# HGRN's tile products in seven visits a group, with the joins of decays in one place

**Trace summary.** The page is one execution under the profiler, slowest core; times in us unless marked ns, Lnnn a source line. Parts: engine busy times, 40 slices in busy tenths (PEclk is TensorE's granted clock), DMA queues, the critical chain, the costliest instruction groups (busy, mean ns, idle before and its releaser), DMA issues.

```text
span 3003.1 us, 57464 instructions
## 1 busy us (share of the span) xinstructions
PE 2973.6 (99%) x22229; PEld 2827.9 (94%) x22229; DVE 1749.6 (58%) x3007; ACT 1351.9 (45%) x2651; POOL 941.3 (31%) x1086
## 2 busy tenths in 40 slices
PE   7999999999999999999999999999999999999999
PEld 5899999999999999999999999999999999998887
DVE  4646857568568576585784623344378455455554
ACT  6446455455554554555645543211253232234443
POOL 0024445246245353462453430000114343340110
PEclk9999999999999999999999999999999999999999
DMA  7723122122122221221222325442312322227652
GB/s 277 250 77 100 43 79 86 43 79 82 46 94 68 63 94 49 78 79 49 74 80 67 121 81 161 138 126 84 125 38 60 87 65 79 74 66 248 201 184 103
DMA packets 294016, 300.29 MB, mean 100 GB/s; under 512 B 13240, under 2 KB 254768, under 8 KB 293808
## 3 DMA queue, kind: packets, MB, share of 16 engines
q1 hardware_dynamic: 247968, 230.17, 24.7%
q10 hardware_dynamic: 45840, 67.27, 7.1%
HBM read 247.93 MB, written 49.46 MB: 99 GB/s over the span
## 4 chain that ended last, share of the span: by engine, by line
PE 94%; DMA 2%; DVE 1%; issue 0%; ACT 0%; DVEq 0%; ACTq 0%
PE bank L892 44%; PE bank L2484 15%; PE bank L2446 12%; PE bank L2495 9%; DMA small<-gate_scratch 2%; PE bank L950 1%; PE bank L962 1%; PE bank L1028 1%; PE bank L963 1%; PE bank L1057 1%; PE bank L964 1%; PE bank L928 1%; PE bank L1032 1%; PE bank L1066 1%; PE bank L935 1%; PE bank L899 1%
## 5 line engine op out<-in xcount | busy, mean ns | idle before, releaser
L892 PE MATMUL bank<-h_hi,w_hi 128*128 128x384 f32 x2496 | 863.5, 346 | 0.0
L892 PE MATMUL bank<-h_hi,w_lo 128*128 128x384 f32 x2496 | 835.7, 335 | 0.0
L892 PE MATMUL bank<-h_lo,w_hi 128*128 128x384 f32 x2496 | 834.9, 335 | 0.0
L892 PEld LDWEIGHTS bank<-h_hi,w_hi 128*128 128x128 f32 x2496 | 468.9, 188 | 12.7 <-issue 7.3
L892 PEld LDWEIGHTS bank<-h_lo,w_hi 128*128 128x128 f32 x2496 | 469.3, 188 | 0.6
L892 PEld LDWEIGHTS bank<-h_hi,w_lo 128*128 128x128 f32 x2496 | 468.5, 188 | 0.0
L2036 POOL TENSOR_TENSOR kq<-kq,fg 128x384 f32<-128x384 f32 x288 | 291.1, 1040 | 161.3 <-PE bank L1028 130.5
L1565 DVE SCALAR_TENSOR_TENSOR acc<-bank,taps,acc 128x372 f32<-128x372 f32 (+5 forms) x512 | 249.1, 507 | 68.0 <-ACT acc L1192 56.7
L1280 ACT ACTIVATE cumb<-cumb,tok_g 128x128 f32<-128x128 f32 x576 | 176.0, 389 | 71.2 <-POOL cumb L1997 71.2
L2446 PE MATMUL bank<-a_hi,v_hi 128*128 128x384 f32 x480 | 161.1, 336 | 1.9 <-DVE v_lo L2915 1.1
L1533 DVE TENSOR_TENSOR w_lo<-raw,w_hi 128x1024 fp32r<-128x1024 f32 x104 | 140.3, 1349 | 38.3 <-ACT w_hi L1173 38.3
(11 more groups left out here) (389 smaller groups left out, 6890.3 us busy)
## 6 DMA issues: line engine op xcount, KB each, us to landing
raw<-in_w_in SPq DMA_DIRECT2D x104, 512.0 KB, 4.2
raw<-in_ffn_w SPq DMA_DIRECT2D x78, 512.0 KB, 5.7
cumb<-cum_scratch SPq DMA_DIRECT2D x72, 512.0 KB, 6.1
ada_late<-in_ada_w SPq DMA_DIRECT2D x8, 2048.0 KB, 9.3
raw_d<-in_ffn_w SPq DMA_DIRECT2D x32, 512.0 KB, 5.4
small<-gate_scratch ACTq DMA_DIRECT2D x72, 192.0 KB, 2.4
hid_scratch<-small SPq DMA_DIRECT2D x20, 576.0 KB, 3.6
s_sum<-hid_scratch ACTq DMA_DIRECT2D x53, 192.0 KB, 3.6
```

Source lines behind the costliest of these rows:

```text
L892: last = pe.matmul(out, w[i][:, k, :], h[:, k, blk(hb)], start=(k == 0 and j == 0), stop=(k == KT - 1 and j == 2))
```

**Timings so far.**

| | before |
|---|---|
| time, median of 3 | 3005.78 us |
| the profiled execution's own time | 3004.95 us |
| its span | 3003.1 us |
| TensorE (PE) busy | 2973.6 us, 99% |
| VectorE (DVE) busy | 1749.6 us, 58% |
| ScalarE (ACT) busy | 1351.9 us, 45% |
| GpSimd (POOL) busy | 941.3 us, 31% |
| chain of work that ended last | PE 94% of the span, DMA 2%, DVE 1% |
| TensorE's granted clock, mean | 0.999 |

**Computes.**

```python
def _hgrn2_scan(q, log_f, k, v, s0):       # T = 128 + 1024 tokens, keys and values 128 wide
    b = jnp.cumsum(log_f..., axis=2)       # inside a chunk
    decay = jnp.exp(jnp.where(causal, b[:, :, :, None] - b[:, :, None, :], -jnp.inf))
    attn = jnp.einsum("bcihk,bcijhk,bcjhk->bcijh", qc, decay, kc)
    o_intra = jnp.einsum("bcijh,bcjhv->bcihv", attn, vc)
    contrib = jnp.einsum("bcjhk,bcjhv->bchkv", kc * jnp.exp(b[:, :, -1:] - b), vc)
    starts, s_fin = _carry_chunk_states(chunk_decay, contrib, s0)
    o_off = jnp.einsum("bcihk,bchkv->bcihv", qc * jnp.exp(b), starts)
...
proj = h @ lw["w_in"]                      # the large product
o_f, _ = _hgrn2_scan(q, log_f[:, :, 0], k[:, :, 0], v, ...)
o_b, _ = _hgrn2_scan(q[:, ::-1], log_f[:, ::-1, 1], k[:, ::-1, 1], v[:, ::-1], ...)
```

**Change tried.** The level products are made a whole level at a time, in seven visits of TensorE to them in a group; the first takes levels 0 and 1. A visit stands at a given place among the eight parts (`k`, three matmuls each) of a unit, counted over the slots, so most stand inside a unit. GpSimd goes through all raising in one list, and waits block by block for the product of that block. ScalarE gathers each block into a buffer of its own (three instead of two). VectorE's joins, before in slots 2, 4, 5 and 6, stand in slot 2 (level 1) and slot 3 (levels 2 to 7), ahead of the convolution of slot 3's unit. Merges and copies move to slots that fit.

```diff
-JOINS = {2: (1, 2), 4: (2, 3), 5: (3, 5), 6: (5, 8)}
+JOINS = {2: (1, 2), 3: (2, 8)}
...
-def steps_in(slot):
-    return [i for i in (2 * slot, 2 * slot + 1) if 0 <= i < NSTEP]
+BURSTS = {16: (0, 1), 31: (2,), 45: (3,), 58: (4,), 70: (5,), 82: (6,), 92: (7,)}
+KA_EARLY = {1: [(1, 0), (1, 1), (1, 2)], 2: [(2, 0)], 3: [(2, 1), (2, 2)], 4: [(3, 0), (3, 1)], 5: [(3, 2)],
+            6: [(4, 1), (4, 2)], 7: [(5, 0)], 8: [(5, 2)]}
+KA_LATE = {5: [(4, 0)], 7: [(5, 1)]}
+UPS = [(lv, b) for lv in range(1, LEVELS + 1) for b in ((0, 2, 1) if lv == LEVELS else range(NB))]
+MERGES = {2: (0, 1), 4: (2,), 5: (3,), 7: (4,), 9: (5,)}
+KEEPS = {10: [(6, 2)], 12: [(7, 1), (7, 2)]}
...
         ka = [sb("ka", [P, BW], F32, hgrn_scope), ktok[3]]
         hs_f = sb("hs_f", [P, NC - 1, P], F32, hgrn_scope)
+        ka.append(hs_f[:, 3:6, :].rearrange("p c n -> p (c n)"))
...
             for k in range(KT):
+                if between is not None and k > 0:
+                    levels_at(g, KT * between + k)
                 for j, (w, h) in enumerate(((w_hi, h_hi), (w_hi, h_lo), (w_lo, h_hi))):
...
+        def levels_at(g, at):
+            for lv in BURSTS.get(at, ()):
+                for b in range(NB):
+                    level_step(g, lv, b)
+        def level_step(g, lv, b):
+            i = step(lv, b)
+            if lv == 0:
+                pe.wait_ge(q_ready, g * 3 + 1)
+            elif lv <= IN_BLOCK:
+                pe.wait_ge(ka_ready.sem, ka_ready.at(g, i - NB + 1))
+            else:
+                raised(pe, g, lv - 1, b)
...
         def hgrn(g, k):
-            for i in steps_in(k):
...
+            levels_at(g, KT * (k + 1))
             for i in turns_in(k):
                 if i == 0:
-                    pe.wait_ge(up_ready.sem, up_ready.at(g, LEVELS * NB))
+                    pe.wait_ge(lv_ready.sem, lv_ready.at(g, NSTEP))
+                if i < 3:
+                    raised(pe, g, LEVELS, b)
...
-            if k == 4:
-                wait(up_ready, g, NB)
+            if k == 3:
+                raised(dve, g, 1, NB - 1)
...
-        def hgrn(g, k):
-            for i in steps_in(k):
+        def hgrn(g):
+            for lv, b in UPS:
+                wait(lv_ready, g, step(lv, b) + 1)
+                if lv == 1:
+                    pool.wait_ge(q_ready, g * 3 + 3)
+                else:
+                    raised(pool, g, lv - 1, b)
+                if lv in (2, 3):
+                    wait(decay_ok, g, {2: 1, 3: 2}[lv])
                 s = 1 << (lv - 1)
                 n = BW // (2 * s)
```

More of the change, by code:

```diff
@@ L63 @@
 Y_FIRST = 10
-ACT_ROUND, DVE_ROUND, DT_ACT, DT_DVE = 10, 99, 6, 16
-def level(i):
-    return i // NB, i % NB
-def steps_in(slot):
-    return [i for i in (2 * slot, 2 * slot + 1) if 0 <= i < NSTEP]
+ACT_ROUND, DVE_ROUND, DT_ACT, DT_DVE = 10, 101, 6, 16
+BURSTS = {16: (0, 1), 31: (2,), 45: (3,), 58: (4,), 70: (5,), 82: (6,), 92: (7,)}
[5 more added lines that the diff above has]
+KEEPS = {10: [(6, 2)], 12: [(7, 1), (7, 2)]}
 def turns_in(slot):
@@ L691, in mixers @@
     rstd_ok, y_final, y_stored, so_stored = sem("rstd_ok"), sem("y_final"), sem("y_stored"), sem("so_stored")
-    hs_loaded, decay_ok = sem("hs_loaded"), Count(sem("decay_ok"), 4)
-    up_ready = Count(sem("up_ready"), LEVELS * NB)
+    hs_loaded, decay_ok = sem("hs_loaded"), Count(sem("decay_ok"), 2)
+    up_ready = Count(sem("up_ready"), len(UPS))
     ka_ready = Count(sem("ka_ready"), IN_BLOCK * NB)
@@ L703, in mixers, with step, raised @@
     hrstd_ok, o_final, o_stored, soh_stored = sem("hrstd_ok"), sem("o_final"), sem("o_stored"), sem("soh_stored")
+    def step(lv, b):
+        return lv * NB + b
+    def raised(eng, g, lv, b):
+        eng.wait_ge(up_ready.sem, up_ready.at(g, UPS.index((lv, b)) + 1))
     def parts_at(k):
@@ L877, in _, with project @@
     def _(pe):
-        def project(g, t, b, hb, cols_n=P):
+        def project(g, t, b, hb, cols_n=P, between=None):
             i, _, n = tile(g, t)
@@ new lines, in levels_at @@
+        def levels_at(g, at):
[10 more added lines that the diff above has]
+                raised(pe, g, lv - 1, b)
+            if b == 0:
+                if lv == 1 or lv == 4:
+                    pe.wait_ge(ms_read, g * NB + (2 if lv == 1 else 3))
+                elif lv == 3 or lv == 5:
+                    pe.wait_ge(v_kept, g * NB + (2 if lv == 3 else 3))
+                elif lv > IN_BLOCK:
+                    pe.wait_ge(lv_merged.sem, lv_merged.at(g, 1 if lv == 6 else 5))
+            for j in range(CB):
+                c = b * CB + j
+                s = 1 << (lv - 1) if lv else 0
+                w = max(BS, s)
+                for t in range(P // w):
+                    rows = slice(w * t, w * (t + 1))
+                    out = lv_out(lv, b)[rows, j * w:(j + 1) * w]
+                    own = slice(c * P + w * t, c * P + w * (t + 1))
+                    other = slice(c * P + w * (t ^ 1), c * P + w * ((t ^ 1) + 1))
+                    if lv == 0:
+                        last = pe.matmul(out, k_sum[:, own], q_t[:, own], start=True, stop=True)
+                    elif lv <= IN_BLOCK:
+                        last = pe.matmul(out.rearrange("p (n two s) -> p n two s", two=2, s=s),
+                                         ka[b][:, j * P + w * t:j * P + w * (t + 1)],
+                                         pairs(1, 2, s, c * P + w * t, w), start=True, stop=True)
+                    else:
+                        last = pe.matmul(out, (kf_t, kb_t)[t % 2][:, own], (qf_t, qb_t)[t % 2][:, other],
+                                         start=True, stop=True)
+            last.then_inc(lv_ready.sem, 1)
@@ L1145, in _ @@
             for k in range(SLOTS):
-                project(g, 6 + k // NB, k % NB, b_tile(k)[1])
+                project(g, 6 + k // NB, k % NB, b_tile(k)[1], between=k)
                 if k == 0:
@@ L1153, in _ @@
         for k in range(8 * NB):
-            project(g, 6 + k // NB, k % NB, k % NB)
+            project(g, 6 + k // NB, k % NB, k % NB, between=k)
             if k == 0:
@@ L1303, in ssd_rstd, with gather_keys, hgrn_late @@
             act.activation(rstd, rstd, ACT.Exp, scale=-0.5).then_inc(rstd_ok, 1)
+        def gather_keys(g, lv, b):
+            if lv == 1:
+                act.wait_ge(q_ready, g * 3 + 3)
+            else:
+                raised(act, g, lv - 1, b)
+            s = 1 << (lv - 1)
+            act.activation(ka[b][:, :].rearrange("p (n two s) -> p n two s", two=2, s=s),
+                           pairs(0, 3, s, b * BW, BW), ACT.Copy).then_inc(ka_ready.sem, 1)
+        def hgrn_late(g, k):
+            for lv, b in KA_LATE.get(k, ()):
+                gather_keys(g, lv, b)
         def hgrn(g, k):
@@ L1311, in hgrn @@
                                   ).then_inc(hs_loaded, 16)
-            for i in steps_in(k):
[L1313 to L1328, removed]
+            for lv, b in KA_EARLY.get(k, ()):
+                gather_keys(g, lv, b)
+            for lv, b in KEEPS.get(k, ()):
+                wait(lv_ready, g, step(lv, b) + 1)
                 w = 1 << (lv - 1)
@@ L1460, in stage_b @@
                     conv_tanh(g, k - 1)
+                hgrn_late(g, k)
                 if k == 12:
@@ L1706, in hgrn @@
         def hgrn(g, k):
[L1707 to L1711, removed]
+            for lv in MERGES.get(k, ()):
+                wait(lv_ready, g, step(lv, NB - 1) + 1)
                 out = at_in[:, :].rearrange("p (c i) -> p c i", i=BS)
@@ L1729, in hgrn @@
                         dve.tensor_copy(at_chunks[rows, :, BS * t:BS * (t + 1)], out[rows])
-            if k in JOINS and k <= 4:
+            if k in JOINS:
                 join_decays(g, k)
@@ L1736, in hgrn @@
                     dve.wait_ge(hs_loaded, g * 32 + 32)
-                    wait(decay_ok, g, 4)
+                    wait(decay_ok, g, 2)
                 cs = range(b * CB, (b + 1) * CB)
@@ L1882, in _ @@
                 b_evac(g, k)
-                if k in JOINS and k > 4:
-                    join_decays(g, k)
                 if k == SLOTS - 1:
@@ L2046, in _ @@
                 ssd(g, k)
[L2047 to L2051, removed]
+            wait(silu_done, g, 0)
+            gather_taps(g + 1)
+            hgrn(g)
             for k in early:
@@ L2056, in _ @@
             ssd(g, k)
-        for k in range(SLOTS):
-            hgrn(g, k)
+        hgrn(g)
     last = [a_unit(G - 1, SLOTS + 8 * NB + i) for i in range(2)]
```

**Predicted.** TensorE, busy without a gap, was taken as the bound. Fewer visits were to gain 1.4 us a group, 11 us over eight, against about 0.1 us of waiting a group and little from VectorE: 2995 us, between 2987 and 3006 us.

**Outcome.** Slower: a run takes 0.59% more time than it did.

The changed kernel takes 3023.18 us (median of 4 runs, 3021.41 to 3026.62) against 3005.68 us (median of 4, 3005.28 to 3006.3). The ratio is 1.0059, with a 95% interval from 1.0046 to 1.0071: 17.5 us slower, where 11 us faster had been forecast.

What follows compares the result with a forecast made beforehand.

Steps and rivals of the forecast that it cites:

- about 0.35 us beside its steps: TensorE's visits to level products: entering and leaving, as the array drains and first weights load in the open, cost 0.35 us.
- save 1.4 us a group: TensorE's visits, per group: entering and leaving falls from 4.0 to 2.6 us, 11 us over eight groups.
- the 0.1 us a group forecast as waiting there: GpSimd's raising between visits: gaps of 8.8 down to 6.2 us against 5.6 to 6.4 us a level; the last is tight.
- I expect little of either on TensorE's path: VectorE: neither joins ahead of the convolutions' first unit nor slack lost to shorter slots should cost TensorE much; no size given.
- all on the path: TensorE: the whole gain from fewer visits, 1.4 us a group, was to shorten the kernel's time.
- The strongest way to the other side: Raising and gathering miss most visits, or late VectorE holds banks: six 0.5 us waits a group, 24 us, 3019 us; chance 0.10.

**Why the prediction was wrong.**

It forecast 2995 us, from 2987 to 3006 us; 3023 us came. The main cause is a row of short joins of decays on VectorE, stretched by GpSimd working beside it, that stood ahead of a convolution whose bank TensorE needs: it held TensorE for 2.6 us in six of the eight groups, and putting the joins back in four places took the kernel from 3023.2 to 3011.2 us.

Held: a visit of TensorE to the level products costs about 0.35 us beside its steps, and seven instead of twelve save 1.4 us a group. The last group, which has no convolutions in the stretch, became 1.4 us shorter (202.2 to 200.8 us), and with VectorE relieved of a quarter of its convolution the seven visits took 2996.1 us where the twelve took 3006.6 us. The Trainium skill says in "TensorEngine Tiling (Array Packing)", section "Key Properties", that changing the tiling mode drains the engine; the 0.35 us a visit, for going from 128x128 to 128x32 and back, agrees with that, without telling the drain from the rest. Held too: GpSimd's raising of levels 2 to 7, 5.1 to 6.5 us each, fits between visits; of the 0.1 us a group forecast as waiting there, none shows.

Failed: the step that put VectorE's part at nothing, "I expect little of either on TensorE's path". It read VectorE as 14.13 of 14.80 us busy in the convolutions before and took the rest for slack enough. With it failed the words that the visits' gain is "all on the path": that held in the last group alone. Two things followed.

The main cause, 12 us of the 17.5 where seven visits stand: the joins of levels 2 to 7 stood in one row between the end of level 1's raising and the convolution of the first unit. With the joins alone put back in four places the changed kernel took 3011.2 us instead of 3023.2 us, and on the kernel before, moving the joins alone took it from 3005.6 to 3028.3 us. The row is long because GpSimd raises level 2 beside it: five joins of 288 down to 18 elements took 5.1 us in group 0, 0.91 to 1.03 us each on average, whatever their size. With GpSimd held back behind the joins the same five took 1.5 us, the stalls fell from 16.9 to 1.7 us in all, and the kernel took 3013.2 us. The prediction never gave the joins a duration. Before, they averaged 0.23 to 0.55 us, spread over the slots, the shortest in a gap of GpSimd. The row ends at 304.0 us in group 0, the convolution at 306.5 us, and TensorE, due at that bank 2.6 us earlier, waits: 16.9 us in seven groups. Behind three of the seven stalls the granted clock fell to its lower level, at about 1.5 us each, which the forecast had not at all. VectorE's wait for level 1's raising sets when the row begins, but makes no stall by itself: with that wait kept (22.5 us of VectorE) and only one join ahead of the convolution, the stall was gone and the kernel took 3008.0 us.

The second cause is why even without that row the kernel is slower than before, 3011.2 us against 3005.6 us. From a group's first convolution to slot 11's unit, two banks go round between TensorE, ScalarE and VectorE. Before, TensorE filled that stretch of 34.5 us, and VectorE was nearly full beside it (behind the length the busy us of TensorE, its weight loads, VectorE, ScalarE and GpSimd):

```profile
299.90:334.70 34.80, 34.80 (x493) 32.70 (x493) 33.38 (x59) 15.13 (x28) 28.54 (x29) 1.00 0.12 35
```

Nothing waited (34.80 us of TensorE, 33.38 us of VectorE), so TensorE was called the bound. With seven visits TensorE needs 32.3 us for the stretch when VectorE is relieved; with the full convolution it lasted 34.4 us in one group and 34.7 in the next, and what TensorE saved turned into waits of 0.3 to 0.7 us at unit starts. What is left is where whole levels moved work out of that stretch: 0.6 us ahead of it and 0.4 us behind it. With a quarter of the convolution left out, the seven visits gained 10.5 us over the twelve, and the twelve gained nothing. So VectorE's load takes the gain. Yet VectorE is not without gaps there: it was busy 32.2 of the 34.4 us, and waited up to 0.65 us for ScalarE to hand over a unit. Visits now stand in some units and not in others, so that units started 4.2 to 5.2 us apart in that stretch with VectorE relieved, where before they stood 4.93 us apart. How much of the loss is VectorE's work and how much this uneven rhythm, no run separates.

One part of VectorE's work became longer, by the same stretching again: with the joins in four places, the three shortest took 0.77 to 0.81 us each where before they took 0.23 to 0.27 us, 1.6 us a group more on VectorE, now beside GpSimd's raising of a whole level. Of the 2.4 us of TensorE's waiting in group 1, 1.5 us stand at the unit starts behind them. With one join of 0.76 us moved ahead of the stretch, the waits in front of them fell by about as much, those behind them stayed, and the kernel took 3008.0 us, 3.3 us less. That without this stretching the seven visits would have gained is likely from these numbers, and shown by no run.

The strongest way to the other side, half a microsecond lost at six visits a group, named a late VectorE that holds banks and gave 3019 us, near what came; but it laid the loss at every visit, where most of it is one stall of 2.6 us at one unit. Its chance of 0.10 was too low with an engine 95% busy beside the path. How the 17.5 us are split depends on the order: seven visits first cost 5.6 us and the joins' place then 12.0 us; the joins' place first costs 22.7 us, and seven visits then give back 5.1 us (3028.3 to 3023.2 us).

Open: why the clock fell behind three stalls and not behind three others of the same length; and how the joins' 12 us divide into stall and dip over all runs. In the two traces the first key transposes of the last group stand at 1775.3 us and, with the joins in four places, at 1765.4 us, 9.9 us apart; three dips of about 1.5 us make 4.4 us of it. The stalls make the other 5.5 us, less than their 16.9 us, as behind them most of the small waits at unit starts are missing. Open too: whether seven visits gain at full load if GpSimd is kept away from the joins of slot 6.

**What to carry to other kernels.**

An engine without a gap is not the only bound where another is 95% busy beside it and two buffers tie them together: ask how long the other's round takes before counting a saving, and try it with the other engine made lighter. What is put in front of the first item of a tight stretch costs by how much it outlasts that item's arrival: one join was free there, six were not. So price such a row in the company in which it will run, not alone. A saving that moves work out of a stretch which another engine paces adds that work to the end.

**What the runs showed of the hardware.**

VectorE's short joins, which read two SBUF operands, lasted beside GpSimd's raising about as long as one of GpSimd's instructions (1.05 us on average), however small they were. The joins, grouped by form (busy us, mean ns of one; the last column is idle time ahead), in the changed kernel:

```profile
L1720 DVE TENSOR_TENSOR fg<-fg 128x288 f32<-128x288 f32 x8 | 7.9, 994 | 0.3
L1720 DVE TENSOR_TENSOR fg<-fg 128x36 f32<-128x36 f32 x8 | 7.3, 915 | 0.3
L1720 DVE TENSOR_TENSOR hdec<-fg 128x18 f32<-128x18 f32 x8 | 7.5, 934 | 0.3
```

and with GpSimd held back behind them:

```profile
L1720 DVE TENSOR_TENSOR fg<-fg 128x288 f32<-128x288 f32 x8 | 3.7, 459 | 0.3
L1720 DVE TENSOR_TENSOR fg<-fg 128x36 f32<-128x36 f32 x8 | 1.6, 197 | 0.3
L1720 DVE TENSOR_TENSOR hdec<-fg 128x18 f32<-128x18 f32 x8 | 1.4, 178 | 0.3
```

An 18-element join went from 178 to 934 ns. The convolution's four multiply-adds, which read one operand from a bank of PSUM, lasted the same with GpSimd and without: in the changed kernel 2.53 us from 308.37 on, while GpSimd stood idle (304.97 to 311.05), and 2.52 us from 334.69 on, inside its raising from 333.51 to 339.66. The Trainium skill says in "GPSIMD Engine Reference", section "1. Specifications", that GpSimd shares its SBUF interfaces with VectorE and that the contention arises with VectorE instructions in a 2-port performance mode or with two SBUF inputs; these rows agree.

Behind idle times of TensorE of 2.56 to 2.59 us the granted clock stayed at its upper level in three groups (2, 3 and 5) and fell to 1.2 GHz for some three microseconds in three others (0, 4 and 6): at once in groups 4 and 6, 1.5 us behind the restart in group 0.
